# The input projection's weight loaded and split by 128-column chunks in order of use, with the norm's weight moved onto the tokens

**Profile.** How to read it: one execution, slowest core, us unless ns; L and a number is a source line. 1 busy time by engine, 2 the same in 40 slices (tenths; PEclk the granted TensorE clock), 3 DMA queues, 4 the chain that set the end, 5 groups by cost and what they waited for, 6 DMA issues and landing times. The chain is left out here.

```text
span 2596.4 us, 47219 instructions
## 1 busy us (share of the span) xinstructions
PE 2165.6 (83%) x13933; PEld 1871.7 (72%) x13934; DVE 1481.4 (57%) x2589; ACT 1256.6 (48%) x2380; POOL 483.7 (19%) x428
## 2 busy tenths in 40 slices
PE   3999999999999948999999659899999999998000
PEld 3998899898899836788888547778777777876000
DVE  5675667776667755666666543434444344443667
ACT  5555555555555534455455334444544454453333
POOL 2000000000000011322222222222223223231553
PEclk9999999999999978999999869999999999999555
DMA  4100110100010125334334267766767566662998
GB/s 150 34 33 32 36 53 32 40 32 32 32 57 32 40 71 165 139 137 144 139 145 145 81 210 247 263 208 205 244 233 242 188 228 232 225 218 104 346 357 333
DMA packets 214814, 382.08 MB, mean 147 GB/s; under 512 B 29505, under 2 KB 146241, under 8 KB 214786
## 3 DMA queue, kind: packets, MB, share of 16 engines
q1 hardware_dynamic: 185826, 284.95, 31.3%
q0 software_dynamic: 24352, 80.02, 9.6%
q10 hardware_dynamic: 4608, 16.78, 1.6%
HBM read 263.68 MB, written 118.02 MB: 147 GB/s over the span
## 5 line engine op out<-in xcount | busy, mean ns | idle before, releaser
L106 PE MATMUL proj<-u_hi,w_lo 128*128 128x256 f32 x1792 | 524.2, 293 | 57.4 <-ACTq L422 28.4
L107 PE MATMUL proj<-u_lo,w_hi 128*128 128x256 f32 x1792 | 507.1, 283 | 0.0
L108 PE MATMUL proj<-u_hi,w_hi 128*128 128x256 f32 x1792 | 506.9, 283 | 0.0
L106 PEld LDWEIGHTS proj<-u_hi,w_lo 128*128 128x128 f32 x1792 | 343.4, 192 | 77.9 <-issue 53.4
L107 PEld LDWEIGHTS proj<-u_lo,w_hi 128*128 128x128 f32 x1792 | 343.7, 192 | 1.2
L108 PEld LDWEIGHTS proj<-u_hi,w_hi 128*128 128x128 f32 x1792 | 343.6, 192 | 0.0
L106 PE MATMUL gu<-gu_hi,x_lo 128*128 (+1 forms) x680 | 280.6, 413 | 10.0 <-DVE gu_lo L1536 6.9
L108 PE MATMUL gu<-gu_hi,x_hi 128*128 (+1 forms) x680 | 272.0, 400 | 0.0
L107 PE MATMUL gu<-gu_lo,x_hi 128*128 (+1 forms) x680 | 272.0, 400 | 0.0
L1384 POOL DMA_INDIRECT xg<-u_rows,idx x88 | 86.0, 978 | 622.6 <-DMA idx<-lists 604.7
L817 POOL MEMSET zeros<- 128x1056 int32 x1 | 1.0, 978 | 947.0 <-POOLq L114 947.0
(11 more groups left out here) (287 smaller groups left out, 4762.6 us busy)
## 6 DMA issues: line engine op xcount, KB each, us to landing
y_rows<-ys SPq DMA_DIRECT2D x84, 512.0 KB
gu_raw<-in_w_gate SPq DMA_DIRECT2D x32, 1024.0 KB, 5.6
gu_raw<-in_w_up SPq DMA_DIRECT2D x32, 1024.0 KB, 8.1
dn_raw<-in_w_down SPq DMA_DIRECT2D x32, 1024.0 KB, 10.1
xt<-in_x SPq DMA_DIRECT2D x34, 512.0 KB, 4.6
mt<-mixT SPq DMA_DIRECT2D x34, 512.0 KB, 4.5
x_tile<-in_x SPq DMA_DIRECT2D x34, 512.0 KB, 5.1
h_rows<-h_tile SPq DMA_DIRECT2D x32, 512.0 KB, 2.6
```

Of the source, the lines that this page charges most:

```text
L106: pe.matmul(out, w_lo, x_hi, start=first, stop=False)
L107: pe.matmul(out, w_hi, x_lo, start=False, stop=False)
L108: return pe.matmul(out, w_hi, x_hi, start=False, stop=last)
```

**Starting point.**

- time, median of 3 runs (lowest to highest): 2603.64 us (2600.02 to 2608.48)
- the profiled execution's span: 2596.4 us
- TensorE busy, of the span: 2165.6 us (83%)
- VectorE busy, of the span: 1481.4 us (57%)
- ScalarE busy, of the span: 1256.6 us (48%)
- DMA, mean over the span: 147 GB/s

**Reference program.**

```python
def rms_norm(x, g):
    y = x * lax.rsqrt(jnp.mean(x * x, axis=-1, keepdims=True) + EPS)
    return y * g

u = rms_norm(h, norm1_g)                     # h: (4096, 1024)
proj = u @ w_in                              # w_in: (1024, 1792)
xr, yr, q, k, v = jnp.split(proj, SPLITS, axis=-1)   # 512, 512, 512, 128, 128
xc = causal_depthwise_conv(xr, conv_w, conv_b)       # 4 taps
rnn = rg_lru(xc, w_rg, b_rg, w_ig, b_ig, lru_lambda) * gelu(yr)
att = sliding_window_attention(q, k, v, attn_sinks)  # 8 heads, 2 KV heads, chunks of 64
h = h + concat(rms_norm(rnn, ga), rms_norm(att, gb)) @ w_out
h = h + hierarchical_moe(rms_norm(h, norm2_g), ...)  # 32 experts, top 2
out = rms_norm(h, final_g)
```

**Patch.** Instead of 128 rows, each load now brings one chunk of 128 columns for all 1024 rows, in the order in which the projections use them, into six staging tiles instead of four. A chunk's pieces are 512 bytes long; a query chunk takes two loads with pieces of 256 bytes, since two heads that lie apart in w_in share a chunk. The splits no longer multiply by the norm's weight. It is broadcast to all partitions (`g1`, 512 KB) and multiplied into the tokens by the instruction that scales them, in each of the 16 groups. ScalarE splits five chunks ahead of the first projection and the other nine between the takes of group 0; in group 0 each projection waits for its own chunk's low part. VectorE builds the score table (`bias`) ahead of the first scaling instead of behind the splits, and the softplus chain stands between its seventh and eighth split. The counts that a DMA queue raises ahead of a transfer (`stores_begun` and the like) become one semaphore, `begun`, for all stages; nothing waits on it. Only the first of those edits outside `project_and_mix` is shown.

```diff
--- before.py
+++ after.py
@@ -108,7 +108,7 @@
-def project_and_mix(nc, x, norm1_g, w_in, conv_w, conv_b, w_rg, b_rg, w_ig, b_ig, lru_lambda, attn_sinks, mixT):
+def project_and_mix(nc, begun, x, norm1_g, w_in, conv_w, conv_b, w_rg, b_rg, w_ig, b_ig, lru_lambda, attn_sinks, mixT):
...
@@ -135,13 +135,15 @@
         ss = sb("ss", [P, TJ, HEADS, P])
-        stage = [t[:].rearrange("p c t -> p (c t)") for t in (rr, ig, t1, xc)]
+        NSTAGE = 6
+        stage = [t[:].rearrange("p c t -> p (c t)").rearrange("p (k n) -> p k n", k=KD)
+                 for t in (rr, ig, t1, xc, yg, ao)]
         pT = sb("pT", [P, HEADS, P])
...
         ident = sb("ident", [P, P])
-        g1 = sb("g1", [P, KD])
+        g1 = sb("g1", [P, D])
         cw, cb = sb("cw", [P, CONV, RC]), sb("cb", [P, RC])
...
@@ -161,34 +163,37 @@
-        FIRST, REST = slice(Q0, D_IN), slice(0, Q0)
+        def chunk_at(m):
+            if m < 2:
+                return (V0, K0)[m]
+            if m < 2 + G:
+                return Q0 + (m - 2) * P
+            return (m - 2 - G) * P
         def w_cols(w, k, m):
-            if m < 2:
-                c0 = (V0, K0)[m]
-            elif m < 2 + G:
-                c0 = Q0 + (m - 2) * P
-            else:
-                c0 = (m - 2 - G) * P
-            return w[:, k, c0:c0 + P]
-        def w_rows_of(w, k, cut):
-            return w[:, bass.ds(k, 1), cut].rearrange("p one n -> p (one n)")
-        NQ = K0 - Q0
-        w_pieces = ([(lambda w, k, v=v: w_rows_of(w, k, slice(Q0, K0)).rearrange("p (c v d) -> p v c d", c=G, v=KV)[:, v],
-                      lambda b, v=v: stage[b][:, 0:NQ].rearrange("p (v c d) -> p v c d", c=G, v=KV)[:, v])
-                     for v in range(KV)] +
-                    [(lambda w, k: w_rows_of(w, k, slice(K0, D_IN)), lambda b: stage[b][:, NQ:D_IN - Q0])],
-                    [(lambda w, k: w_rows_of(w, k, REST), lambda b: stage[b])])
+            return w[:, k, chunk_at(m):chunk_at(m) + P]
+        def w_chunk(w, m):
+            return w[:, :, chunk_at(m):chunk_at(m) + P]
+        def pieces_of(m):
+            if 2 <= m < 2 + G:
+                return [(slice(64 * v, 64 * v + 64), Q0 + (v * G + (m - 2)) * HD) for v in range(KV)]
+            return [(slice(0, P), chunk_at(m))]
+        def staged_by(m):
+            return sum(len(pieces_of(c)) for c in range(m % NSTAGE, m + 1, NSTAGE))
         consts_in = sig("consts_in", 0)
-        gate_w_zero, const_ready = sig("gate_w_zero", 0), sig("const_ready", 0)
+        const_ready = sig("const_ready", 0)
         tables_ready, lambda_abs, lambda_exp = sig("tables_ready", 0), sig("lambda_abs", 0), sig("lambda_exp", 0)
         g1_in = sig("g1_in", 0)
-        w_staged = [sig(f"w_staged{b}", 1, step=16) for b in range(4)]
-        w_hi_done, w_lo_done = sig("w_hi_done", 4), sig("w_lo_done", 4)
+        w_staged = [sig(f"w_staged{b}", 0, step=16) for b in range(NSTAGE)]
+        w_hi_done, w_lo_done = sig("w_hi_done", 0), sig("w_lo_done", 0)
         x_in = [sig(f"x_in{j}", 1, 1, 16) for j in range(TJ)]
...
@@ -204,35 +209,28 @@
         a_stored, b_stored = sig("a_stored", 1, 1, 16), sig("b_stored", 1, 1, 16)
-        stores_begun = sig("stores_begun", 2)
         step = Chain(ctx, nc, "dve_step", 4 * TJ + 3 * RC + 12)
-        NCONST, CONST_STEPS = 5 + CONV + 4, 9
+        NCONST, CONST_STEPS, IOTA_STEPS = 5 + CONV + 4, 10, 5
         x_tiles = x.rearrange("(t p) n -> t p n", p=P)
...
         def _(sp):
-            w_chunks = w_in[0].rearrange("(k p) n -> k p n", p=P)
-            def stage_w(k, b, cut):
-                w_staged[b].by(sp.dma_start(stage[b][:, 0:cut.stop - cut.start], w_chunks[k, :, cut]))
+            w_rows = w_in[0].rearrange("(k p) n -> p k n", p=P)
+            def stage_w(m):
+                for cut, c0 in pieces_of(m):
+                    w_staged[m % NSTAGE].by(sp.dma_start(stage[m % NSTAGE][:, :, cut],
+                                                         w_rows[:, :, c0:c0 + (cut.stop - cut.start)]))
...
                 x_in[j].by(sp.dma_start(xt[:, j], x_tiles[j]))
-            sp.dma_start(g1[:], norm1_g[0].rearrange("(c p) -> p c", p=P),
-                         allow_slow_non_contiguous=True).then_inc(g1_in.sem, 16)
-            for b in range(4):
-                stage_w(b, b, FIRST)
-            for b in range(4):
-                w_lo_done.wait(sp, 0, b + 1)
-                stage_w(4 + b, b, FIRST)
-            with sp.Fori(2, 4) as n:
-                for b in range(4):
-                    w_lo_done.wait(sp, n, b - 3)
-                    sp.sem_inc(stores_begun.sem, 1)
-                    stage_w(n * 4 + (b - KD), b, REST)
+            sp.dma_start(g1[:], norm1_g[0].partition_broadcast(P)).then_inc(g1_in.sem, 16)
+            for m in range(NCH):
+                w_lo_done.wait(sp, 0, m - NSTAGE + 1)
+                stage_w(m)
             sp.sem_inc(a_stored.sem, 16)
...
@@ -243,12 +241,12 @@
                 rnn_done.wait(sp, g, 1)
-                sp.sem_inc(stores_begun.sem, 1)
+                sp.sem_inc(begun, 1)
                 a_stored.by(sp.dma_start(mix_rows[:, 0:RC, bass.ds(g * TOK, TOK)], ao[:]))
...
                 ot_taken.wait(sp, g, TJ)
-                sp.sem_inc(stores_begun.sem, 1)
+                sp.sem_inc(begun, 1)
                 b_stored.by(sp.dma_start(mix_rows[:, RC:, bass.ds(g * TOK, TOK)], bT[:]))
...
@@ -263,7 +261,6 @@
         def _(pool):
-            pool.memset(wg[:], 0.0).then_inc(gate_w_zero.sem, 1)
             pool.memset(ident[:], 0.0).then_inc(const_ready.sem, 1)
...
@@ -276,14 +273,15 @@
                 pool.memset(t[:], 0.0).then_inc(const_ready.sem, 1)
-            for dst, src in ((cb, conv_b), (brg, b_rg), (big, b_ig), (lam, lru_lambda)):
+            pool.memset(wg[:], 0.0).then_inc(const_ready.sem, 1)
+            for dst, src in ((lam, lru_lambda), (cb, conv_b), (brg, b_rg), (big, b_ig)):
                 pool.dma_start(dst[:], src[0].rearrange("(c p) -> p c", p=P),
...
                             allow_slow_non_contiguous=True).then_inc(consts_in.sem, 16)
-            pool.wait_ge(gate_w_zero.sem, 1)
+            pool.wait_ge(const_ready.sem, CONST_STEPS)
             for s, w in enumerate((w_rg, w_ig)):
...
@@ -298,6 +296,8 @@
             def project(g, m):
+                if isinstance(g, int):
+                    w_lo_done.wait(pe, 0, m + 1)
                 proj_taken.wait(pe, g, m - 1)
...
@@ -346,7 +346,6 @@
                 transpose_u(-1, j)
-            pe.wait_ge(w_lo_done.sem, KD)
             pe.sem_inc(pv_done.sem, 1)
...
@@ -356,7 +355,6 @@
                 if isinstance(g, int):
-                    pe.wait_ge(w_lo_done.sem, 2 * KD)
                     pe.wait_ge(consts_in.sem, 16 * NCONST)
...
@@ -402,8 +400,9 @@
-            def split_hi(n, b, k, dst, src):
-                return a.activation(dst(w_hi, k), src(b), ACT.Copy, scale=g1[:, bass.ds(k, 1)])
+            def split_hi(m):
+                w_staged[m % NSTAGE].wait(a, 0, staged_by(m))
+                w_hi_done.by(a.activation(w_chunk(w_hi, m), stage[m % NSTAGE], ACT.Copy))
...
@@ -411,20 +410,11 @@
                 take_hi(-1, j)
-            a.wait_ge(g1_in.sem, 16)
-            for first in (0, 2):
-                with a.Fori(first, first + 2) as n:
-                    for b in range(4):
-                        w_staged[b].wait(a, n, 1)
-                        for dst, src in w_pieces[first // 2]:
-                            ins = split_hi(n, b, n * 4 + (b - KD * (first // 2)), dst, src)
-                        w_hi_done.by(ins)
+            for m in range(5):
+                split_hi(m)
             a.sem_inc(proj_taken.sem, 2)
...
             a.sem_inc(ot_taken.sem, 1)
-            a.wait_ge(lambda_abs.sem, 1)
-            a.activation(lb[:], la[:], ACT.Exp, scale=-1.0).then_inc(lambda_exp.sem, 1)
             def take(g, m, dst, scale=1.0):
...
@@ -470,16 +460,29 @@
                 take(g, 0, vT[:, CHUNK:])
-                if not first:
+                if first:
+                    a.wait_ge(lambda_abs.sem, 1)
+                    a.activation(lb[:], la[:], ACT.Exp, scale=-1.0).then_inc(lambda_exp.sem, 1)
+                    split_hi(5)
+                    split_hi(6)
+                else:
                     gelu_sigmoid(g - 1)
                 take(g, 1, kT[:, CHUNK:])
-                if not first:
+                if first:
+                    split_hi(7)
+                    split_hi(8)
+                else:
                     decay_root(g - 1)
...
                 for j in range(TJ):
+                    if first:
+                        split_hi(9 + 2 * j)
+                        split_hi(10 + 2 * j)
                     square_x(g, j)
...
                 rms(g)
+                if first:
+                    split_hi(13)
                 take(g, 5, qT[:, 3], scale=HD ** -0.5)
...
@@ -532,32 +535,38 @@
                 for j in range(TJ):
```

(67 more changed lines are left out.)

**Estimate beforehand.** TensorE was taken to set the stage's pace, waiting for VectorE's addition in every group; 15 us of longer scaling less 5.5 us of earlier start gave 9.5 us slower, 2613 us, range 2603 to 2623 us.

**Effect.** The edit hardly moved the run time (+0.33%).

The changed kernel takes 2610.49 us in the median of 20 runs (2605.02 to 2615.62), the kernel before beside it 2603.2 us. The ratio is 1.0033 with a 95% interval of 1.0024 to 1.0042, so it is slower by 6.2 to 10.9 us. A second measurement of both kernels gave a ratio of 1.0038 (1.0019 to 1.0058). The kernel before took 2603.2, 2593.7 and 2599.8 us in the three rounds of measurements told of here, so each kernel is compared with the kernel before of its own round.

The account below looks back on a forecast made before the run.

Parts of the forecast that it names:

- the main term: Token scaling on VectorE, ahead of the score table's addition: a second tensor adds 1.0 us per group, 15 us over 15 groups.
- The gain at the start: Group 0: first product after five chunks, seventh projection at 56 to 57 us in place of 62.2, 5 to 6 us gained.
- One sentence of the mechanism: VectorE's work before the addition hangs on TensorE's projections of the same group, so the scaling's 1.0 us is not absorbed.
- The early start: Group 0: first product at 26 us (22 to 32), then 30 us to the seventh projection; 5 to 6 us gained.
- the mechanism that was named: Group 0: splits and next tokens' squares precede query-chunk takes, those tokens load behind all of w_in; the early gain shrinks.
- pieces of 512 bytes cost little: Loads of w_in at the start: a load in pieces of 512 bytes lands in 4.5 us.

**Why the prediction was right.**

The prediction gave 2613 us and 9.5 us slower; measured were 2610.5 us and 6.2 to 10.9 us slower. The direction and the mechanism of the main term were right. The gain at the start was put too low, a cost by the clock was missing, and these two partly cancelled; that the total came out so near is in part luck. One sentence of the mechanism was too narrow.

**The main cause: the second tensor in the scaling of the tokens.** It was put at 1.0 us per group in 15 groups, fully on TensorE's path, and so it was: the two scalings of a group, which VectorE does right ahead of the score table's addition, went from 1.42 to 2.48 us together, and TensorE's wait for that addition from 1.0 to 2.1 us, 14.9 us more over 14 groups. With the second factor taken out of the changed kernel again, the groups took 55.82 us as before and the kernel was 5 to 11 us faster than before the change; with a second factor of ones put into the kernel before, and nothing else, it took 22 to 31 us longer. The page "VectorE: DVE Perf Modes" of the Trainium skill (section "The perf-mode tier table") gives a float32 `tensor_scalar` in SBUF about half the time of a `tensor_tensor`, 1227 against 2293 ns for 2048 elements. The traces agree in kind for the two instructions of this kernel: the scaling with one tensor took 0.75 us and the one with two 1.28 us, for the same 1024 elements, a ratio of 1.7.

**A step that was missing: the clock.** The prediction counted only the wait. Behind that wait, now 2.1 us long, the granted clock fell from 1.00 to 0.57 over the next 4 us in some groups, near the lower of its two levels, 1.2 of 2.4 GHz. Those groups took 57.56 us and the others 56.89, against 55.82 before; there were 8 of the one kind and 6 of the other, and in a second execution 7 and 7. So the 14 distances cost 8 x 1.74 + 6 x 1.07 = 20.3 us, and 5.4 us of that are the clock's. A dip costs more than the 0.67 us by which it lengthens a group: it swallows a wait of 0.8 us for the gates, which only the groups without a dip still have. In the kernel before, whose wait is 1.0 us, and with the second factor taken out of the changed kernel, or the scaling moved behind VectorE's run of work, the clock stayed at 1.00 in these groups. The page "TensorE: Matmul & The Clock Gate" (section "What's actually happening") of the Trainium skill says that the clock stands at half when TensorE has been idle. That agrees with the trace in kind; why 2.1 us of idleness do it in only half of the groups, no run here shows.

**The early start: right in kind, put too low.** The first product was put at 26 us and came at 24.26; from there to the seventh projection, which follows ScalarE's copy of the sixth chunk's result, 30 us were reckoned and 29.3 measured. So that copy ended at 53.5 us and not at 56 to 57, and 8.7 us were gained and not 5.5. The gain of 18.5 us at the first product did shrink by the mechanism that was named: a square of the next tokens stands ahead of ScalarE's copies of the query chunks, and the loads of those tokens stand behind all of w_in in the queue, whose last chunk was issued only at 40.77 us, behind VectorE's softplus chain and a split. ScalarE waited 8.18 us for the tokens. With only these loads moved ahead of the seventh chunk, the copy ended at 46.4 us. In the whole time that saving did not show (a ratio of 1.0036 to the kernel before). A clock at half had its part here too, which was not foreseen: the sixth projection, behind a wait of 6.40 us, took 5.3 us and not 2.9. That pieces of 512 bytes cost little was only partly so: those loads of w_in took 4.6 to 11.4 us to land where 4.5 us were expected, but ScalarE waited for none of them.

**The sum.** In the profiled execution the stage had lost 11.8 us by the last group's scaling: 20.5 us in the 14 distances less 8.7 us that the first group's end was ahead. The forecast was 15 less 5.5, or 9.5 us. Both terms were too small, by about 5 and 3 us, and most of that cancelled, which is luck. The whole time moved by 6.2 to 10.9 us, somewhat less than the 11.8 us; what the later stages gave back, if anything, no run here shows, as they scatter by several microseconds between executions.

**"What VectorE does before it hangs on TensorE's own projections of the same group, so nothing absorbs the delay": true, but too narrow.** It points to the work ahead of the addition, and suggests that the scaling only has to come behind it. Put behind the addition, the kernel was slower still: 2619 us, 26 us above the kernel before. The scaling then delayed the softmax and the gates, TensorE waited 1.9 us per group for the first and 1.2 us for the second, and behind these waits the clock fell in 8 of 14 groups, down to 0.50; the groups without a dip took 56.89 us as in the changed kernel. What lengthens the groups is VectorE's unbroken run from the recurrence to the last softmax. With the scaling placed behind that run, in the idle time, with the same 2.48 us of work, the wait vanished, a group took 54.66 us, and the kernel 2571.7 us: 38 us less than the changed kernel, and 1.0% less than before the change.

**What to carry to other kernels.**

Before moving a factor out of a one-time preparation into the loop, price it on the loop's engine: here a one-time saving of 8.7 us stood against 1.07 us or more in each of 15 groups. Look for the longest run without a gap on an engine that the busiest one waits for: in both places tried within that run the longer scaling gave groups of at least 56.89 us, and behind it it cost nothing that shows. And if an early start waits for something, look at what is queued ahead of it: here tokens that were needed early stood behind weights that were not.

**What the runs showed of the hardware.**

- A wait of TensorE of 2.06 us can be followed by a stretch at half the granted clock. It cost a group 0.67 us net and came in 7 or 8 of 14 groups; the waits of 1.0 us were never followed by one. With two waits of 1.8 and 1.2 us close together the clock fell in 8 of 14 groups, and such a group took 1.4 to 2.8 us longer.
- Loads in pieces of 256 bytes were slow. The DMA engines are busy in all stretches below (columns: stretch, us, busy us of PE, PEld, DVE, ACT and POOL, granted clock, DMA share, GB/s). In the changed kernel the query chunks come from 12 to 20 us, with the gates' weights beside them, nearly all in pieces below 512 bytes (4024 of 4257 packets); from 26 to 34 us other chunks come in pieces of 512 bytes. The third line is the kernel before, from 40 to 44 us, which loads w_in and tokens in rows of 4 KB.

```profile
12.00:20.00 8.00, 3.44 (x16) 3.23 (x16) 5.74 (x6) 4.76 (x5) 2.12 (x4) 0.96 1.24 165
26.00:34.00 8.00, 8.00 (x56) 8.00 (x56) 1.80 (x3) 4.24 (x7) 0.00 (x0) 0.78 1.21 291
...
40.00:44.00 4.00, 1.25 (x6) 1.28 (x7) 2.73 (x3) 2.69 (x3) 0.00 (x0) 1.00 0.95 358
```

The page "DMA: Bandwidth & Descriptors" (section "Specifications") of the Trainium skill names 512 bytes as the least for full rate. The first two stretches agree that pieces below it are slower, 165 for 291 GB/s; but the pieces of 512 bytes did not reach the 358 GB/s of the large ones.

- Issuing loads in small pieces took long while others were under way. The two loads of the first query chunk, 256 KB each in pieces of 256 bytes, occupied SyncE for 6.90 us; those in pieces of 512 bytes took 1.0 to 2.0 us each from 22 to 30 us and 0.37 us from 33.87 us on. In the kernel before no load of w_in took more than 0.84 us. Whether the size of the pieces or their number in the queue does it, no run here shows.

```profile
3.88 6.90 SPq L225 DMA_DIRECT2D t<-in_w_in  x2
...
18.15 0.33 SPq L219 DMA_DIRECT2D rr<-in_w_in  x1
```
